# A hybrid decoder step: the first expert block is picked already transposed, by products 128 columns wide

## The diff under test

The operands of the pick swap places. Before, `chosen` is the stationary operand (the weights) and 512 channels of `x` move, so the result has rows on partitions. After, 128 channels of `x` with a stride of 8 (`x[..., q::KD]`) are the stationary operand and `chosen`, 128 columns wide, moves: the result is the turned block. It lands in PSUM banks 0 and 1, in the layout that the transposes left there, and signals `xgT_ps` after each half. The copies to `xg[0]` and the transposes of the first block go, and `h_full(0, None)` waits for each half of the turned block on its own. ScalarE's `turn_full(0)`, which copies banks 0 and 1 to `xgT[0]`, stays as it is.

```diff
# scalar_layer
             act.sem_inc(y_out0, 16)
             act.sem_inc(y_out1, 32)
-            act.wait_ge(r_pos_ps, upto(r_pos_ps, 3))
-            f(xg[0][:, SLAB:], ps[:, 5, :], ACT.Copy).then_inc(r_exp, 1)
             act.wait_ge(stored, own(stored, 0))
             turn_full(0)
             act.wait_ge(x_sent, upto(x_sent, 16 * NT * TOP_K))
# vector_layer
             link(V.scalar_tensor_tensor(r_first, r_pos[:, :, 0], 1.0, r_pick[:, 0:NT, 0], ALU.add, ALU.mult))
             tt(chosen, rep(counting, NT), b3(r_first, BLOCK), ALU.is_equal).then_inc(r_picked, 1)
-            dve.wait_ge(r_pos_ps, upto(r_pos_ps, 2))
-            V.tensor_copy(xg[0][:, 0:SLAB], ps[:, 4, :]).then_inc(r_picked, 1)
# tensor_layer
             pe.wait_ge(y_free, upto(y_free, NT))
             pe.wait_ge(r_picked, upto(r_picked, 2))
-            for hf in range(2):
+            for q in range(KD):
                 for t in tiles:
-                    m = mm(ps[:, 4 + hf, :], chosen[0:rows[t], t, :], x[0:rows[t], t, hf * SLAB:(hf + 1) * SLAB], start=(t == 0), stop=(t == NP))
-                m.then_inc(r_pos_ps, 1)
+                    m = mm(ps[:, q // 4, q % 4 * P:(q % 4 + 1) * P], x[0:rows[t], t, q::KD], chosen[0:rows[t], t, :], start=(t == 0), stop=(t == NP))
+                if q % 4 == 3:
+                    m.then_inc(xgT_ps, 1)
             pe.wait_ge(planned, upto(planned, 2))
...
             def h_full(i, before):
 
                 pe.wait_ge(w13_in0, i * 32 + 32)
-                pe.wait_ge(xgT_sb, i * 3 + 2)
+                if before is not None:
+                    pe.wait_ge(xgT_sb, i * 3 + 2)
                 for q in range(KD):
+                    if before is None and q % 4 == 0:
+                        pe.wait_ge(xgT_sb, q // 4 + 1)
...
-            pe.wait_ge(r_picked, upto(r_picked, 3))
-            pe.wait_ge(r_exp, upto(r_exp, 3))
-            turn_full(0)
             h_full(0, None)
```

More of the change, by code:

```diff
@@ L116 @@
     "sigm_done": 1, "e_rsb": 8, "e_p": 8, "c_vx": 5, "c_w": 20, "d_Tsb": 8,
-    "d_exp": 16, "d_pTsb": 16, "rms_r": 3, "o_low": 1, "o_rstd": 5, "r_exp": 3, "rows_moved": 2,
+    "d_exp": 16, "d_pTsb": 16, "rms_r": 3, "o_low": 1, "o_rstd": 5, "r_exp": 2, "rows_moved": 2,
     "n_std": 5, "idx_set": 2, "chain_v": 0, "z_sb": N_UNITS[0], "norm_sum": 1, "ws_s8": 1, "va_ready": 1, "w_sums": SUMS[0],
@@ L123 @@
     "e_pm": 8, "e_dg": 8, "e_xs": 8, "e_lf": 8, "e_ym": 8, "d_dg": 4, "d_ncr": 4, "d_lgx": 16, "d_y": 4,
-    "rms_s": 3, "merged": 3, "m_sb": 10, "y_free": 5, "o_var": 5, "ln_n": 5, "r_lg": 1, "r_e2": 1, "r_picked": 3,
+    "rms_s": 3, "merged": 3, "m_sb": 10, "y_free": 5, "o_var": 5, "ln_n": 5, "r_lg": 1, "r_e2": 1, "r_picked": 2,
     "planned": 2, "n_mean": 5, "n_done": 5, "xT_ps": 20, "z_ps": N_UNITS[0], "ws_ps": 2, "gate_ps": 1, "a_ps": 1,
@@ L128 @@
     "d_T": 4, "d_row": 4, "d_lg": 16, "d_pT": 16, "d_o": 16, "m_ps": 10, "e_fin": 1, "o_ps": 5,
-    "r_ps": 5, "r_pos_ps": 3,
+    "r_ps": 5, "r_pos_ps": 1,
 }
@@ L2543, in tensor_layer @@
             pe.wait_ge(r_picked, upto(r_picked, 1))
-            picked = lambda t: r_pick[0:rows[t], t, :]
             G = NT * EXPERTS
```

## What the kernel has to compute

```python
def hier_moe(x, w_rg, b_rg, w_re, b_re, w1, w3, w2):
    g_logits = xf @ w_rg + b_rg                       # 4 groups
    g_idx = jnp.argmax(g_logits, -1)
    ...
    top_v, top_i = lax.top_k(e_logits, TOP_K_IN_GROUP)  # 2 of the group's 4 experts
    ...
    h = jax.nn.silu(jnp.einsum('btd,edf->btef', x, w1)) * jnp.einsum('btd,edf->btef', x, w3)
    return jnp.einsum('btef,efd->btd', h * gates[..., None], w2)
```

## Where the time went without the edit

| | |
|---|---|
| median of 3 runs | 1504.81 us |
| the three runs | 1500.6, 1504.81, 1511.64 us |
| profiled execution: time / span | 1513.53 / 1511.7 us |
| mean granted TensorE clock | 0.922 |
| TensorE busy | 1363.7 us (90%) |
| TensorE weight loads busy | 766.2 us (51%) |
| VectorE / ScalarE / GpSimd busy | 700.2 / 315.0 / 131.9 us |
| chain that ended last, by engine | TensorE 67%, issue 15%, VectorE 8%, DMA 4%, ScalarE 3% |

### One profiled run, no edit

One profiled execution on the slowest core, in us unless ns is written; L12 is line 12 of the kernel. 1 busy time (PEld: TensorE's weight loads), 2 busy tenths in 40 slices (PEclk: granted clock), 3 DMA queues, 4 the chain that ended last, 5 costly groups with the idle time before them and its releaser, 6 DMA issues.

```text
span 1511.7 us, 19926 instructions
## 1 busy us (share of the span) xinstructions
PE 1363.7 (90%) x7656; PEld 766.2 (51%) x7656; DVE 700.2 (46%) x1397; ACT 315.0 (21%) x637; POOL 131.9 (9%) x118
## 2 busy tenths in 40 slices
PE   8999999989999689999599999998999987999980
PEld 6454446655654445554246554565655453555540
DVE  3686654556654521111435855455676443111117
ACT  2010024423311111111211010443332011111122
POOL 0000201100000060000200002011100005000002
PEclk9999989988689689999799999899897987999995
DMA  9308935677341469999803221567762234999975
GB/s 302 99 16 265 295 85 196 227 188 211 112 139 56 140 235 400 397 404 377 300 34 113 78 66 63 147 245 210 171 244 84 58 139 155 379 397 399 399 297 187
DMA packets 137678, 313.97 MB, mean 208 GB/s; under 512 B 51332, under 2 KB 83076, under 8 KB 116484
## 3 DMA queue, kind: packets, MB, share of 16 engines
q1 hardware_dynamic: 109616, 194.81, 37.4%
q0 software_dynamic: 12672, 86.51, 16.9%
q10 hardware_dynamic: 15316, 31.62, 5.9%
HBM read 265.56 MB, written 47.35 MB: 207 GB/s over the span
## 4 chain that ended last, share of the span: by engine, by line
PE 67%; issue 15%; DVE 8%; DMA 4%; ACT 3%; POOL 2%; ACTq 1%; SPq 0%; POOLq 0%; DVEq 0%
PE ps L2150 16%; PE ps L2521 7%; PE ps L2196 6%; PE ps L2589 4%; PE ps L2345 4%; PE ps L2133 2%; PE ps L2306 2%; DVE z L1228 2%; PE ps L2596 2%; PE ps L2327 2%; DMA ring<-in_w 2%; PE ps L2626 2%; ACT ring L913 1%; PE ps L2433 1%; PE ps L2032 1%
## 5 line engine op out<-in xcount | busy, mean ns | idle before, releaser
L1228 DVE TENSOR_TENSOR z<-z,ps 128x512 f32<-128x512 f32 (+1 forms) x118 | 68.3, 600 | 287.8 <-ACT z L913 212.4
L2150 PE MATMUL ps<-ring,x 128*128 128x512 f32 x400 | 178.6, 601 | 0.0
L913 ACT ACTIVATE ring<-ps 128x512 f32<-128x512 f32 (+2 forms) x186 | 95.8, 542 | 254.3 <-PE ps L2345 138.3
L913 ACT ACTIVATE z<-ps 128x512 f32<-128x512 f32 (+3 forms) x137 | 71.6, 535 | 346.7 <-PE ps L2589 130.2
L2589 PE MATMUL ps<-ring,z 128*128 128x512 f32 x304 | 140.1, 615 | 3.9 <-DMA ring<-in_w 2.3
L2150 PEld LDWEIGHTS ps<-ring,x 128*128 128x128 f32 x400 | 75.2, 192 | 90.4 <-issue 89.4
L2345 PE MATMUL ps<-tab,kbuf 128*128 128x128 f32 x512 | 87.9, 298 | 16.9 <-ACT ring L913 14.7
L2589 PEld LDWEIGHTS ps<-ring,z 128*128 128x128 f32 x304 | 58.0, 196 | 72.5 <-issue 71.6
L865 POOL DMA_INDIRECT kbuf<-in_cache_k,idx_k x32 | 33.8, 1055 | 541.5 <-DVE small L1470 331.1
L2345 PEld LDWEIGHTS ps<-tab,kbuf 128*128 128x128 f32 x512 | 60.1, 150 | 34.8 <-issue 18.1
L2196 PE MATMUL ps<-ring,xT 128*128 128x512 f32 (+1 forms) x192 | 72.7, 537 | 0.8 <-ACT xT L913 0.8
(11 more groups left out here) (287 smaller groups left out, 1896.8 us busy)
## 6 DMA issues: line engine op xcount, KB each, us to landing
ring<-in_w SPq DMA_DIRECT2D x114, 1024.0 KB, 10.9
ring<-in_w_in SPq DMA_DIRECT2D x16, 1024.0 KB, 6.2
expert_rows<-zero SPq DMA_DIRECT2D x1, 13056.0 KB, 54.3
expert_rows<-z ACTq DMA_DIRECT2D x19, 512.0 KB, 7.9
z<-expert_rows ACTq DMA_DIRECT2D x17, 512.0 KB, 11.0
ring<-in_w_in SPq DMA_DIRECT2D x4, 2048.0 KB, 14.3
z<-expert_rows ACTq DMA_DIRECT2D x19, 256.0 KB, 9.2
expert_rows<-z ACTq DMA_DIRECT2D x38, 128.0 KB, 6.2
```

The costliest lines, as they stand in the source:

```text
L913: return nc.scalar.activation(out, in_, fn, **kw)
L1228: return V.tensor_tensor(out, a, b, op)
L2150: m = mm(ps[:, bank, :], turned[:, k, :], part[:, k, :], start=(k == 0), stop=(k == QK - 1))
```

## Expected

TensorE was taken as alone on the path before the experts' loop and as pacing that loop. Gains of at most 2.8 us (second layer) and perhaps 4 (first) sum to about 6 off 1504.8: 1499 us, range 1491 to 1507.

## On the chip

The kernel now needs 1.2% more time.

| | before | after |
|---|---|---|
| median (6 runs each) | 1509.82 us | 1529.33 us |
| lowest to highest | 1500.6 to 1523.18 | 1518.51 to 1533.18 |
| ratio after / before | | 1.0115, 95% interval 1.0067 to 1.0162 |
| profiled execution: time / span | 1513.53 / 1511.7 us | 1518.51 / 1516.6 us |
| TensorE busy / instructions | 1363.7 us / 7656 | 1371.1 us / 7760 |

The kernel is 1.15% slower, 17 us by the ratio (10 to 24 by its interval). The change raised TensorE's count of passes by 104: 120 more in the two picks, 16 transposes fewer.

A forecast was written before the change was run, and what follows sets the result against it.

The forecast's parts named there:

- The price of a pass: Pick, each layer: about 16 cold passes, then 64 at 0.12 us: 3.5 + 7.7 = 11.2, say 11.7 us.
- the warm price: Pick at the risen clock: 0.12 us per pass, read from a warm group of 8 strided transposes taking 1.16 us.
- The cold price: Pick at granted clock 0.5: 0.22 us per pass, from 10 such passes taking 2.21 us.
- The clock rises after 3.4 us as in the old pick: Pick, each layer: cold for 3.4 us like the old one, giving about 16 cold passes, then 64 warm.
- a warmer start of that product: First full block's product behind the pick: 7.13 us warm against 9.5; keeping half of this gains 1.2 us more.
- What the change removes: Between pick and first product: both slab copies, 8 transposes and their waits leave the path, some 4.3 us.
- TensorE's load of the plan: Between pick and first product: TensorE's register load of the plan now stands bare, an estimated 1.2 us.
- The bound by the half block's rows: Second layer: half block's turn needs rows loaded after the scatter, some 5.9 us, so the gain is at most 2.8 us.
- The other side that was named: Pick: narrow passes never raise the clock, 80 at 0.22 make 17.6 us, product 3 us later per layer, 1511 us.

## Review

### Why the prediction was wrong

**The main cause.** The new pick loads `x` into the array with a stride of 8 float32 elements (32 bytes), and such a load keeps a pass of 128 columns at 0.27 to 0.30 us at either clock, where contiguous loads give 0.27 us at 0.5 and 0.15 us at 1.0. 80 passes made 23.9 us in each layer, where the old pick's 20 passes of 512 columns took 11.2 and 10.9 us. With the stride alone taken away the pick took 14.1 and 13.8 us and the kernel ran 0.8% faster than the one before (ratio 0.9918, 0.9877 to 0.9958); with it, 1.15% slower (1.0115, 1.0067 to 1.0162). Counted to the half block's turn, the two layers lost 15.4 us, and 17 us were measured.

The point on memory stands in the Trainium skill too: the page "SBUF — State Buffer", section "Door 1: The DMA port swizzle", says that SBUF has lines of 16 bytes and that at least two accesses per line are needed for full bandwidth. By this rule stride 2 (two elements per line) should be free and stride 8 slow, and the runs agree: 14.35 us at stride 2, 23.46 at stride 4, 23.9 at stride 8. The same paragraph puts the limit of free striding at 4 float32; the measurement at stride 4 says that 4 is already slow (seen at the low clock alone, 0.293 us a pass against 0.270 at stride 2). The Trainium skill's page "TensorE: Matmul & The Clock Gate", section "LDWEIGHTS (loading the stationary operand)", makes a load's time depend on its columns alone, at 128 columns 107 ns by its formula (an estimate); at the high clock loads of the same 128 columns took 335 ns with the stride and 192 ns without it, so here the measurement decides.

**The price of a pass: the step that failed.** The prediction took the warm price of 0.12 us per pass from a group of 8 strided transposes, reasoning that their stationary operand has the same stride. It does, but a transpose doesn't pay for the stride. When these very transposes were made products with the identity, their loads rose from 193 to 334 ns and the pass from 0.145 to 0.25 us. The group had the right shape and stride and the wrong kind of instruction. The cold price, 0.22 us, came from products with contiguous operands and 80 columns; strided passes of 128 columns at the same clock took 0.298. Both prices were low for contiguous loads too (0.270 and 0.150 us measured). The pick was put at 11.7 us and took 23.9: a term too small by 12 us per layer, 24 in all. Some 10 us of each 12 are the stride (the slow loads and the clock that stayed low with them), as the contiguous pick of 14 us shows, and 2 are the two prices. So the forecast of 6 us gained turned into 17 lost.

**The clock rises after 3.4 us as in the old pick: wrong, but not the main cause.** The granted clock stayed at 0.5 through all 23.9 us. It looks like the culprit, and it was the first theory. Dummy products that had the pick start at 1.0 changed its length from 23.9 to 23.6 us; a pick with 256 columns per pass ran at 1.0 for most of its time and took 25.5 us. Strided passes of 128 columns took 0.274 us at 1.0 instead of 0.298, so the high clock throughout would have saved 2 us of 23.9, an estimate. The low clock came with strided loads and 128 columns together: the clock rose when the stride was taken away, and also when it stayed and the passes had 256 columns. Why it stayed low isn't settled by these runs. Part of its price lies behind the pick, in a first product of 8.8 and 9.3 us instead of 7.13, and the kernel before paid the same there (9.4 and 9.5 us). So the 1.2 us per layer forecast from a warmer start of that product came to 0.5 and 0.2 us. TensorE showed no idle time in the 23.9 us at 0.5, and the pick started at 1.0 fell back to 0.5 without a gap.

**What the change removes: right.** Two copies, 8 transposes and their waits, forecast at some 4.3 us (5.0 and 4.3 us in the two layers before), left the path: the product follows the pick with no idle time. The estimated 1.2 us for TensorE's load of the plan did not appear at all. With the stride gone, pick start to product start took 14.0 and 13.8 us, near the forecast 13, but that is partly luck: the pick itself was 2 us longer than its 11.7, and the missing 1.2 us made up for half of it.

**The bound by the half block's rows: near in size by luck, not reached.** The prediction let the second layer gain at most 2.8 us, since these rows would land 21.9 us after the pick's start. With contiguous loads the half block's turn waited 0.2 and 0.3 us for exactly this transfer and ran 21.3 and 21.2 us after the start, a gain of 3.5 us in that layer. Two terms of the forecast missed in opposite ways: the load was issued 17.6 and 17.2 us after the pick's start, not 16.0, since the last scatter landed later (17.5 and 17.1 us after the start; before, 16.0 and 15.9), and the turn could start 3.8 and 4.0 us behind that, not 5.9. In the kernel as changed the load went out 24.0 us after the pick's start, TensorE arrived at 32.5 and 33.1 us and didn't wait for it, so the bound played no part.

**The other side that was named, and the range.** The strongest way to a slower kernel was put in the prediction as "the passes never raise the clock, 0.22 us each, 1511 us". Its direction came true and its clock was observed, but its mechanism wasn't the one at work and its price was too low: at 0.298 us the delay was 7.6 and 8.5 us per layer instead of 3. The upper end of the range, 1507 us, gave the price of a pass no room, and a slowdown of over 1% a chance of 0.04, although four times as many passes as before hung on a rate read from one group.

### What to carry to other kernels

A swap of stationary and moving operand moves the stride too: look at which operand reads what, and keep the stationary operand of a float32 product contiguous, or at a stride of at most 2 elements. Take the price of a pass from a group that is the same kind of instruction, with the same stride and the same clock; transposes are no stand-in for products. Where passes are slow at the low clock, see whether they speed up at the high one (a few dummy products ahead show it, for as long as the clock holds) before the clock is blamed.

### What was not expected of the hardware

- A product's load of a stationary operand with 32 bytes between elements (float32, 128 columns) takes about 335 ns at clock 0.5 and at 1.0, where contiguous ones go from 333 to 192 ns. At 8 bytes between elements it takes 196 ns. With 16 bytes the pick was as slow as with 32 (23.46 us), seen at 0.5 alone.
- A transpose with the same operand, 32 bytes between elements, loads in 193 ns.
- The granted clock can fall from 1.0 to 0.5 while TensorE shows no idle time: in the strided pick of 128 columns started at 1.0 it was 1.0 in the first 3.4 us, 0.56 in the next 4 us and 0.50 in the 4 us behind. With 256 columns per pass and the same loads it stayed at 1.0.
